# The dense layer's last turn inside the down projection, and a new order of work in the second layer's mixer

**Profile.** The page is one execution under the profiler, slowest core; times in us unless marked ns, Lnnn a source line. Parts: engine busy times, 40 slices in busy tenths (PEclk is TensorE's granted clock), DMA queues, the critical chain, the costliest instruction groups (busy, mean ns, idle before and its releaser), DMA issues.

```text
span 1672.1 us, 19579 instructions
## 1 busy us (share of the span) xinstructions
PE 1532.2 (92%) x6992; PEld 1172.2 (70%) x6992; DVE 1171.7 (70%) x1201; ACT 921.4 (55%) x793; POOL 62.6 (4%) x109
## 2 busy tenths in 40 slices
PE   3998888999799777999999999999999999999992
PEld 1564457888555444888888888888888888888881
DVE  2254554444535455698888888888888888888884
ACT  1212134343221213577877877877777778777771
POOL 6000000000000000100000000000000000000001
PEclk8988898999899889799999999999999999999996
DMA  9959877865285955599999999999999999999972
GB/s 311 360 140 418 317 258 245 285 211 164 81 250 173 400 198 185 205 392 369 387 380 375 377 380 376 394 361 384 376 381 368 395 379 363 390 373 379 388 284 88
DMA packets 189930, 524.22 MB, mean 314 GB/s; under 512 B 10816, under 2 KB 71376, under 8 KB 183744
## 3 DMA queue, kind: packets, MB, share of 16 engines
q1 hardware_dynamic: 164240, 492.36, 79.9%
q0 software_dynamic: 7344, 20.72, 3.7%
q10 hardware_dynamic: 18304, 10.60, 2.0%
HBM read 506.03 MB, written 17.60 MB: 313 GB/s over the span
## 4 chain that ended last, share of the span: by engine, by line
PE 80%; DVE 7%; ACT 5%; DMA 4%; issue 3%; ACTq 0%; POOL 0%; DVEq 0%; POOLq 0%
PE PS L569 21%; PE PS L571 20%; PE PS L570 20%; PE PS L643 6%; PE PS L575 5%; PE PS L858 2%; DMA ring<-in_w_in 2%; DVE parts L1892 2%; PE PS L589 1%; DMA ring<-in_ada_w 1%; ACT arena L1164 1%; ACT parts L1321 1%; PE PS L673 1%; PE PS L657 1%; DMA o<-in_norm_g 1%
## 5 line engine op out<-in xcount | busy, mean ns | idle before, releaser
L1892 DVE TENSOR_TENSOR parts<-ring,parts 128x2048 fp32r<-128x2048 f32 x338 | 770.6, 2290 | 112.9 <-ACT parts L1321 111.6
L1321 ACT ACTIVATE parts<-ring 128x2048 fp32r<-128x2048 f32 x338 | 647.7, 1919 | 215.9 <-PE PS L571 215.8
L569 PE MATMUL PS<-parts 128*128 128x512 f32 x1608 | 634.7, 395 | 11.7 <-DVE parts L1892 4.1
L570 PE MATMUL PS<-parts 128*128 128x512 f32 x1608 | 628.3, 391 | 0.0
L571 PE MATMUL PS<-parts 128*128 128x512 f32 x1608 | 628.3, 391 | 0.0
L569 PEld LDWEIGHTS PS<-parts 128*128 128x128 f32 x1608 | 303.0, 188 | 78.8 <-DVE parts L1892 7.9
L571 PEld LDWEIGHTS PS<-parts 128*128 128x128 f32 x1608 | 302.8, 188 | 64.5
L570 PEld LDWEIGHTS PS<-parts 128*128 128x128 f32 x1608 | 303.2, 189 | 61.8 <-issue 0.2
L643 PE MATMUL PS<-ring,xnT 128*128 128x420 f32 (+1 forms) x320 | 125.9, 548 | 4.1 <-ACT xnT L1139 3.8
L1472 DVE TENSOR_TENSOR parts<-ring,parts 128x2048 fp32r<-128x2048 f32 x33 | 75.5, 2288 | 51.6 <-PE PS L571 50.2
L643 PEld LDWEIGHTS PS<-ring,xnT 128*128 128x128 f32 x320 | 63.0, 203 | 56.5 <-issue 48.9
(11 more groups left out here) (288 smaller groups left out, 894.0 us busy)
## 6 DMA issues: line engine op xcount, KB each, us to landing
ring<-in_moe_w SPq DMA_DIRECT2D x336, 1024.0 KB, 6.9
ring<-in_ada_w SPq DMA_DIRECT2D x48, 1024.0 KB, 12.0
ring<-in_w_in SPq DMA_DIRECT2D x32, 840.0 KB, 6.0
ring<-in_ffn_w SPq DMA_DIRECT2D x44, 512.0 KB, 5.0
ring<-in_w_out SPq DMA_DIRECT2D x16, 1024.0 KB, 7.0
ring<-in_ffn_w SPq DMA_DIRECT2D x11, 1024.0 KB, 4.9
expert_rows<-zeros ACTq DMA_DIRECT2D x17, 512.0 KB, 4.2
ring<-in_w_in SPq DMA_DIRECT2D x8, 832.0 KB, 4.7
```

What stands on the lines that cost most here:

```text
L569: mm(out, s_hi, m_hi, start=start, stop=False)
L570: mm(out, s_hi, m_lo, start=False, stop=False)
L1321: A(w_hi(j), slot(n), ACT.Copy).then_inc(hi_ready, 1)
L1892: TT(w_lo(j, 3), slot(W0 + j), w_hi(j).bitcast(f32), ALU.subtract).then_inc(split_done, 1)
```

**Starting point.**

| what | before |
|---|---|
| median of three runs | 1674.56 us |
| the profiled execution | 1673.66 us, span 1672.1 us |
| TensorE (PE) matmul busy | 1532.2 us (92%) |
| VectorE (DVE) busy | 1171.7 us (70%) |
| ScalarE (ACT) busy | 921.4 us (55%) |
| end of the dense layer (turn of the last block to the first transposes of layer 1's norm) | 436.27 to 453.27 us |
| layer 1's input projection and mixer, to the last output projection | 456.83 to 649.03 us |
| chain that ended last | PE 80%, DVE 7%, ACT 5%, DMA 4%, issue 3% |

**Computes.**

```python
def block(x, cvec, l, ctx):
    mod = (jax.nn.silu(cvec) @ ada_w[l] + ada_b[l])[:, None, :]
    sh1, sc1, g1, sh2, sc2, g2 = jnp.split(mod, 6, axis=-1)
    o, new = token_mixer(rms_norm(x, norm1_g[l]) * (1 + sc1) + sh1, lw, ctx)
    ...
# token_mixer: one input projection, three head groups (A windowed attention,
# B mLSTM, C latent attention), one output projection
    aq, ak, av, bq, bk, bv, bo, bg, cq, ckv, ckr = jnp.split(xn @ lw['w_in'], IN_SPLITS, axis=-1)
    ...
    return o @ lw['w_out'], new
def swiglu(x, w1, w3, w2):
    return (jax.nn.silu(x @ w1) * (x @ w3)) @ w2
# channel: layer 0 a dense swiglu (D_FF 2816), layer 1 the top 2 of 8 experts
```

**Change tried.** In the dense layer, the down projection of the last block but one is done for stream 0, then the last turn, then the same down projection for stream 1, then the last block's. VectorE splits the last down weights ahead of the last block's lower parts. In layer 1, modulation group 4 leaves the mixer: five of its pieces stand ahead of the norm's transposes, three behind them, and its turn inside the input projection of stream 0, whose banks move to 0 and 1. Group A of stream 1 moves from behind group C of stream 0 in between its steps, and the nine pieces of modulation group 5 stand between the steps of groups B and C of stream 1.

```diff
-PHASE_1 = """
+PHASE_1 = {0: """
 A0 i1 A0 i1 A0 i1 A0 B0 i1 B0 i1 n1 B0 i1 i1 B0 B0 t0 i1 C0 t0 i1 C0 t0 i1 C0 a a a a a C0 g1 a C0 a a C0 a C0
-"""
+""", 1: """
+A0 i1 A0 i1 A0 i1 A0 B0 i1 B0 i1 n1 B0 i1 B0 B0 t0 i1 C0 t0 t0 i1 C0 i1 C0 i1 A1 A1 C0 g1 C0 l1 c1 A1 C0 A1 C0
+"""}
 PHASE_2 = {0: """
...
 """, 1: """
-A1 l1 a A1 a c1 a A1 a A1 B1 a B1 a B1 o0 o0 B1 B1 C1 t1 a C1 t1 t1 C1 o0 a o0 C1 a C1 o0 C1 r0 r0 C1
+a B1 a B1 a B1 o0 o0 B1 B1 a C1 t1 C1 t1 t1 a C1 o0 a o0 C1 a C1 a o0 C1 r0 r0 a C1
 """}
...
+            if l == 1:
+                for k in range(KD):
+                    ada_load(g_ada, k)
+                g_ada += 1
...
+        def in_bank(l, s, n):
+            return (6 if s else 0) + n % 2 if l else 2 + 4 * s + n % 2
...
+            if g == early_of[0]:
+                return 2, 3
...
-                def down(f):
+                def down(f, streams=(0, 1)):
                     hi, lo = split_weights(first["w2", f])
-                    for s in range(2):
+                    for s in streams:
...
-                    down(f - 1)
+                    if f < N_FF - 1:
+                        down(f - 1)
+                down(N_FF - 2, (0,))
                 turn(N_FF - 1)
+                down(N_FF - 2, (1,))
                 down(N_FF - 1)
...
                 if l == 1:
+                    for i in range(5):
+                        next(ada)
                     norm_T(l, 0, 0)
+                    for i in range(3):
+                        next(ada)
                 in0, out1 = in_proj(l, 0), out_proj(l, 1)
                 for i in range(10):
                     next(in0)
                     if l == 1 and i == 3:
                         norm_T(l, 0, 1)
+                    if l == 1 and i == 6:
+                        next(ada)
...
                     if f + 1 < N_FF:
                         split_lo(first["up", f + 1, 1])
+                    else:
+                        split_lo(first["w2", f])
                     for s in range(2):
                         wait("hT_hi", 2 * f + s + 1)
...
-                    split_lo(first["w2", f])
+                    if f + 1 < N_FF:
+                        split_lo(first["w2", f])
```

More of the change, by code:

```diff
@@ L44 @@
 """, 1: """
-A1 l1 a A1 a c1 a A1 a A1 B1 a B1 a B1 o0 o0 B1 B1 C1 t1 a C1 t1 t1 C1 o0 a o0 C1 a C1 o0 C1 r0 r0 C1
+a B1 a B1 a B1 o0 o0 B1 B1 a C1 t1 C1 t1 t1 a C1 o0 a o0 C1 a C1 a o0 C1 r0 r0 a C1
 """}
-PLAN = [PHASE_1.split() + PHASE_2[l].split() for l in range(2)]
+PLAN = [(PHASE_1[l] + PHASE_2[l]).split() for l in range(2)]
 CONST = {}
@@ L603, in chunks @@
                 while True:
-                    if g == g_after_1[g > early_of[0]]:
+                    if g == g_after_1[g >= early_of[0]]:
                         wait("oC", 2 * (g >= early_of[0]) + 1)
@@ L634, in in_proj @@
                 norm_done(l, 0, s)
-                b0 = 2 + 4 * s
                 for n in range(5):
@@ L642, in in_proj @@
                         for k in range(4):
-                            last = mm(bank(b0 + n % 2, c), xnT[:, s, 4 * half + k, :], w[:, k, :],
+                            last = mm(bank(in_bank(l, s, n), c), xnT[:, s, 4 * half + k, :], w[:, k, :],
                                       start=(half == 0 and k == 0), stop=(half == 1 and k == 3))
@@ L906, in down @@
                             last.then_inc(Q["down_mm"], 1)
-                    last.then_inc(slot_used, 1)
+                        if s == 1:
+                            last.then_inc(slot_used, 1)
                 wait("xs_ready", 1)
@@ L1154, in in_proj @@
                     c0, c1 = IN_CUTS[n:n + 2]
-                    A(h[:, s, c0:c1], bank(2 + 4 * s + n % 2, c1 - c0), ACT.Copy).then_inc(Q["h_ready"], 1)
+                    A(h[:, s, c0:c1], bank(in_bank(l, s, n), c1 - c0), ACT.Copy).then_inc(Q["h_ready"], 1)
                     yield
@@ L1395, in _ @@
                         norm_out(l, 0, 1)
+                if l == 1:
+                    for i in range(KD + 1):
+                        next(ada)
                 act.wait_ge(small_in[l], 16 * (N_SMALL + l))
```

**Outcome.** Run time went down by 0.61%.

The changed kernel takes 1664.11 us (median of 8 runs, 1659.34 to 1669.12) against 1675.89 us (8 runs, 1670.16 to 1678.89) for the kernel before. The ratio is 0.9939, with a 95% interval of 0.9914 to 0.9963. By the ratio that is about 10 us, with 6 to 14 us possible (the medians differ by 11.8 us), where 20 us were forecast. The profiled execution after took 1665.5 us, with a span of 1663.9 us.

The account below looks back on a forecast made before the run. The prediction took TensorE, where the change acts, to be waiting on chains through the other engines, not full. Its terms were 5 + 1 + 16 - 2 = 20 us gained, so 1654.5 us, range 1646 to 1666.

Parts of the forecast that it names:

- The dense layer's end: At the dense layer's last turn: one stream's twelve down matmuls, 2.8 us, go into TensorE's gap; 5 us gained.
- The norm wait: Around layer 1's norm transposes: five modulation pieces fill idle TensorE, three more stand behind; net about 1 us gained.
- Group A of stream 1 goes into group C's waits: In layer 1's mixer: group A of stream 1 runs inside stream 0's group C, saving 16 of 17 us.
- Groups B and C of stream 1: In layer 1's mixer: nine modulation pieces in place of five, partly in idle time, cost about 2 us.
- The experts: Behind layer 1's mixer: they stay as they are, with no term in the sum.

**Why the prediction was wrong on the mixer, and how its other steps fared.**

The forecast was 1654.5 us, 20 us less; the kernel gained about 10 us and took 1664.11 us. The direction was right; the size was about half of what was forecast.

The main cause: the clock of TensorE. In layer 1's mixer the change takes out the modulation pieces that stood in TensorE's waits, and puts a group of small score, transpose and output matmuls there. From 538 us on the granted clock was 0.50 nearly all the way to group B of stream 1, and these products took up to twice their time (36 output products 7.92 us). With matmuls on constants added in TensorE's waits, and nothing else, the clock was 1.00, the same products took 4.22 us, and the stretch from the q product of group C of stream 0 to the first matmul of group B of stream 1 fell from 41.28 to 34.01 us. The low clock thus cost 7.3 us of the gain there, and 3.0 us more behind it, up to stream 1's output projection (67.56 against 64.61 us). The missing pieces are not all that sets the clock: with stream 1's norms put one step of group A later, and no work added, the stretch took 34.87 us, and its clock was back at 0.93 and 1.00 in the second half. What decides it between these orders is open.

- *The dense layer's end gives 5 us, since one stream's down product fits into the wait for the last turn.* Right in its place: from the turn of the last block but one to the first residual 19.74 us became 14.70 us. But this part alone, in the kernel before, didn't make the kernel faster (1673.15 against 1670.33 us, ratio 0.9995 to 1.0044). In its profile the unchanged work behind it took 8 us longer, at a lower clock. The forecast carried the five us to the end of the kernel as they were; why they got lost without the rest of the change is open.
- *The norm wait gives about 1 us: five modulation pieces fill it, three behind the transposes cost 1.5 us, the higher clock gives 2 us back.* Right within about half a us: from the first residual to the projection 12.54 us in place of 12.28, the first 32 projection matmuls 11.47 us in place of 13.28 (clock 1.00 in place of 0.87), together 1.6 us gained.
- *Group A of stream 1 goes into group C's waits, and 16 of its 17 us go.* This is the step that failed. (The 17 us were read up to group B's transposes; to its first matmul at 575.74 us they are 16.3.) The stretch named above fell by 1.7 us, from 42.96 to 41.28 us. Two things were wrong in the step. First, it put the clock at nothing: the modulation pieces that left these waits counted only as load that goes. With group A of stream 1 put back behind group C, and the rest of the change kept, the stretch took 51.28 us at the low clock, 8.3 us more than in the kernel before, whose modulation pieces it lacks; with matmuls on constants in its waits it took 40.22 us at the full clock. Second, the overlap was counted as if one group's whole time could vanish in the other. At full clock, moving the group took the stretch from 40.22 to 34.01 us: 6.2 us, not 16. Each engine takes the steps of both groups in one written order, so each group also waits for the other: group C's 12 transposes start at 540.1 us though VectorE had their operand ready at 537.8 us, because group A's scores stood ahead of them; ScalarE copies those transposes at 545.3 us, behind group A's exponentials; group A's output product waits until 555.9 us for a copy that VectorE does behind stream 1's norms. With the clock held, the change thus brought 42.96 - 34.01 = 9.0 us in this stretch, 7 us under the forecast, and the low clock took 7.3 us of these 9. The waits just named are read from the profile; how much each costs was not measured. Up to 2.8 us of the 7 can be the piece of stream 1's input projection that the new order moves behind the q product, ahead of group A: the forecast has no term for it, and no run puts it back.
- *Groups B and C of stream 1, with nine pieces in place of five, lose 2 us.* The number fits (1.4 us more up to the output projection, 67.56 against 66.18 us), but by luck. With the clock held in the waits ahead of it, the same order of pieces took 64.61 us, 1.6 us less than in the kernel before. So the additional pieces are not what the 1.4 us are; they go with the clock of this part, 0.86 on average in the changed kernel and 0.92 with the matmuls on constants ahead.
- *The experts stay as they are.* Right: 1030.18 us before and 1029.98 us after, from the output projection on.

With the clock held the changed kernel took 1653.06 us, ratio 0.9909 (0.9875 to 0.9943), about 15 us less than the kernel before. Its timed difference to the changed kernel as it is (ratio 0.9939, 0.9914 to 0.9963) is about 5 us by the ratios, and the intervals overlap; it is the stretch, 41.28 against 34.01 us, and the durations of its products that carry the reading.

**What to carry to other kernels.**

Work that fills TensorE's waits has two prices: what it adds to the chain, and what its absence costs through the clock. Before taking it out, read the granted clock of the stretch and ask what the remaining matmuls (here transposes and score products with waits between them) will be granted alone. And when two chains of steps are laid into each other, walk through each engine's order for the steps that now stand behind the other chain's; the gain is what is left after those, not the length of the shorter chain (here 6.2 us at full clock, where 16 were counted on). A number that comes out as forecast is no proof of its reason: the 2 us forecast for groups B and C were met by way of the clock.

**What the runs showed of the hardware that was not expected.**

The clock was at its lower level while TensorE was busy. In the changed kernel it was busy for 7.00 of 7.00 us from 525 us on at a clock of 1.00, and the clock was 0.50 from 538 us on; from 556 to 562 us it was busy for 6.00 of 6.00 us, in output products, at 0.50. With matmuls on constants in the waits ahead of the same products it stayed at 1.00, through the products as well.

The part of the kernel that no run changed varied as well: the turn of the dense layer's last block but one started between 415.5 and 424.8 us in the eight profiles. A 5 us difference can't be read from two spans; it can be read from a stretch between two pieces of work.
